# A two-layer recurrent backbone: the gating chain in two token units, scores among the projections, modulation rows by DMA

## The chip, the cores and the metric

The kernel runs on the 8 cores of one Trainium2 chip. Each core computes one element of the batch of 8, and the cores don't talk to each other. The metric is the device time in microseconds of the slowest core. A core has TensorE (PE, its weight loads PEld), VectorE (DVE), ScalarE (ACT), GpSimd (POOL) and SyncE (SP), which issues DMAs here. Matmul results lie in PSUM, 8 banks of 512 float32 columns (pb[0] to pb[7]).

## The reference

Layer 0 is a gated linear recurrence with 16 heads of 128 columns, in both directions over 256 context and 2048 latent tokens; layer 1 is a gated diagonal recurrence with a width-4 convolution.

```
def hgrn2_mixer(h_ctx, h_lat, w_in, lb, norm_g, w_out, need_ctx):
    def prep(hh):
        q, v, zf, zb, g = jnp.split(hh @ w_in, 5, axis=-1)
        q = jax.nn.silu(q.astype(F32))
        def forget(z):
            f = lb + (1.0 - lb) * jax.nn.sigmoid(z.astype(F32))
            return _heads(jnp.log(f)), _heads(1.0 - f)
        ...
    def readout(o, g):
        o = _rms(o.transpose(0, 2, 1, 3), norm_g.reshape(H, V)).reshape(B, T, H * V)
        return (o * jax.nn.silu(g.astype(F32))).astype(w_out.dtype) @ w_out
# per layer: h = rms(x, norm_g) * (1 + scale) + shift ; x = x + gate * mixer(h), with shift, scale, gate = silu(c) @ ada_w + ada_b
# layer 1: xb, g = h @ w_in ; xb = conv(xb) ; a, u from sigmoid gates of xb ; h = a * h + u both ways ; y = (hf + hb) * silu(g) @ w_out
```

## The kernel before

A core holds its 2304 tokens as 18 tiles of 128, in chunks of 64. After the normalization the layer-0 code (pe_heads, act_heads, dve_heads, pool_heads) runs 17 slots: in slot s it projects head s+1 (hp) and does the attention of head s (ha). Every engine has its own in-order program, and semaphores alone tie them together; the order is written out in these functions.

The projection of a head is 20 groups of 8 matmuls (pe_proj, L713): five token blocks (four of 512 and one of 256 columns) times q, forward gate, backward gate and g, into the banks pb[0] and pb[1] in turn. ACT evicts each with Silu or Tanh (L1066, L1070, L1075). Between the groups PE transposes K of head ha (pe_kt, L742), ACT copies the result (L1084), and PE multiplies it with the values (pe_M, L761); DVE carries the states on with 34 steps (dve_states, L1415, L1419), and GpSimd scales them (pool_states, L482). Then the gating chain of head hp runs in two token units, chunks 0 to 7 and 8 to 17: ACT Ln (L1098), DVE four scans (L1445 to L1451), GpSimd the ends of the chunks (pool_ends, L461 to L464), ACT four exps (L1104 to L1108), DVE Q and K (L1464, L1468). Beside it stands the attention of head ha: scores (L779 to L784) in nine units, masked by DVE (L1436), output blocks (L814 to L822), squares, their sum by PE (L833), the norm by ACT (Ln and exp, L1139, L1141) and the readout by DVE (L1476, L1479). One value unit (pe_v, L728) makes the values of two token tiles for the next pair of heads. In slots 0 to 7 PE also makes a piece of a modulation row (pe_wm, L672), which DVE copies and SP stores.

In the last slot SP loads the rows (sp_mod_rows, L295 to L301), DVE finishes them, and PE broadcasts them to 128 partitions in four groups of four float32 matmuls (pe_rows, L692), which ACT copies. Then pe_mid multiplies the gated heads with the output weights (L614; loaded by load_wo0, L439, while heads 0 to 13 come back by DMA, L328, and 14 and 15 stay in SBUF), adds the residual on DVE, normalizes and transposes (L624). A barrier ends layer 0. Layer 1 (pe_rg, act_rg, dve_rg) runs 16 slots: product (L892), centre tap by ACT (L1182), three taps by DVE (L1524, L1529), cast (L1190), gates (L919), scans.

## Time and profile before

| | us |
|---|---|
| median of three runs | 2191.45 |
| lowest, highest | 2187.61, 2304.79 |
| the profiled execution | 2190.97 |
| its span, slowest core (fastest) | 2189.4 (2175.5) |
| busy: PE, DVE, ACT, POOL | 1728.7, 1502.9, 1306.5, 421.3 |

The span goes from the first to the last instruction. An engine's busy time is an average over stages with different limits, so the time of a stage is read from who waits for whom in it. The granted clock is given as a share of 2.4 GHz; 0.50 is 1.2 GHz.

### The profile page before, as it was taken

How to read it: one execution, taken by the hardware profiler on the slowest of the kernel's cores; microseconds unless marked ns; L12 is line 12 of the kernel's file. 1: busy time of each engine (PE TensorE's matmuls, PEld its weight loads, DVE VectorE, ACT ScalarE, POOL GpSimd, SP SyncE). 2: the span in 40 equal slices, each digit the busy share in tenths (PEclk: the TensorE clock that was granted, in tenths of full speed). 3: DMA queues.
4: the chain of work that ended last, by engine and by line, in shares of the span. 5: the costliest groups of instructions: out<-in, count | busy, mean ns of one | idle time of the engine just before them, and what ended most of it. 6: DMA issues, size and time to landing. Idle time of an engine off the chain costs nothing.

```text
span 2189.4 us, 34541 instructions; the slowest of 8 cores (2175.5 to 2189.4 us)
## 1 busy us (share of the span) xinstructions
PE 1728.7 (79%) x10496; PEld 914.5 (42%) x10496; DVE 1502.9 (69%) x1824; ACT 1306.5 (60%) x1664; POOL 421.3 (19%) x860
## 2 busy tenths in 40 slices
PE   2768878888889887888888579976777777776787
PEld 1345545545555455554554334432232223232333
DVE  2735577557755676557765726644989999999786
ACT  2734555555554555555655323327899999998812
POOL 1012212221122112221122300000231323232000
PEclk9789989999899898998998559988889898988989
DMA  9212131223222112102110534612231323132436
GB/s 197 84 28 46 31 65 30 51 41 55 43 47 43 34 36 40 31 12 45 35 26 17 84 84 158 211 55 29 29 47 21 48 30 48 20 44 71 143 103 207
DMA packets 121699, 135.41 MB, mean 62 GB/s; under 512 B 98064, under 2 KB 98192, under 8 KB 117418
## 3 DMA queue, kind: packets, MB, share of 16 engines
q0 software_dynamic: 42208, 54.53, 16.5%
q1 hardware_dynamic: 76240, 70.28, 11.2%
q10 hardware_dynamic: 3072, 8.39, 1.2%
q8 instruction: 90, 1.47, 0.3%
q14 instruction: 89, 0.73, 0.1%
HBM read 155.82 MB, written 36.08 MB: 88 GB/s over the span
## 4 chain that ended last, share of the span: by engine, by line
PE 51%; issue 17%; DVE 15%; ACT 13%; POOLq 1%; POOL 1%; DVEq 1%; DMA 0%; ACTq 0%; SPq 0%
PE ps L713 20%; PE ps L614 6%; PE ps L631 5%; PE ps L728 3%; PE ps L892 3%; DVE arena L1571 2%; PE ps L919 2%; DVE arena L1451 2%; PE ps L902 2%; POOLq L422 1%; ACT arena L1206 1%; DVE arena L1449 1%; DVE arena L1524 1%; PE ps L692 1%; PE ps L742 1%
## 5 line engine op out<-in xcount | busy, mean ns | idle before, releaser
L713 PE MATMUL ps<-arena 128*128 128x512 bf16 (+1 forms) x2560 | 539.0, 364 | 8.2 <-ACT arena L1066 7.4
L713 PEld LDWEIGHTS ps<-arena 128*128 128x128 bf16 x2560 | 246.1, 99 | 248.3 <-issue 40.2
L1419 DVE SCALAR_TENSOR_TENSOR arena<-arena,small,ps 128x128 f32<-128x128 f32 x512 | 145.0, 342 | 212.2 <-PE ps L761 193.5
L482 POOL TENSOR_SCALAR arena<-arena,small 128x128 bf16<-128x128 f32 x544 | 196.0, 380 | 476.4 <-DVE arena L1415 246.6
L919 PE MATMUL ps<-arena 128*128 128x512 bf16 (+1 forms) x640 | 178.4, 401 | 62.8 <-ACT arena L1206 49.7
L892 PE MATMUL ps<-arena 128*128 128x512 bf16 (+1 forms) x640 | 155.5, 411 | 62.9 <-DVE arena L1529 61.5
L1075 ACT ACTIVATE arena<-ps 128x512 f32<-128x512 f32 (+1 forms) x160 | 88.8, 555 | 173.1 <-PE ps L713 172.4
L1206 ACT ACTIVATE arena<-ps,rgvh 128x512 f32<-128x512 f32 (+1 forms) x320 | 181.2, 657 | 13.6 <-PE ps L919 9.6
L728 PE MATMUL ps<-arena 128*128 128x256 bf16 x1152 | 171.8, 314 | 20.0 <-DVE arena L1427 20.0
L728 PEld LDWEIGHTS ps<-arena 128*128 128x128 bf16 x1152 | 123.4, 112 | 52.7 <-issue 22.0
L1524 DVE SCALAR_TENSOR_TENSOR arena<-ps,rgv,arena 128x2047 f32<-128x2047 f32 (+1 forms) x48 | 112.2, 2337 | 47.5 <-ACT arena L1182 47.5
L902 PE MATMUL ps<-arena 128*128 128x512 bf16 x512 | 121.3, 394 | 28.6 <-ACT arena L1219 28.2
L614 PE MATMUL ps<-arena 128*128 128x512 bf16 x576 | 129.2, 384 | 9.4 <-DMA arena<-o 9.4
L516 POOL TENSOR_TENSOR arena<-arena 128x2048 f32<-128x2048 f32 x14 | 63.4, 4529 | 371.3 <-DVE arena L1547 371.3
L919 PEld LDWEIGHTS ps<-arena 128*128 128x128 bf16 x640 | 54.2, 104 | 186.9 <-issue 178.7
L892 PEld LDWEIGHTS ps<-arena 128*128 128x128 bf16 x640 | 68.2, 108 | 151.4 <-issue 106.4
L1436 DVE TENSOR_TENSOR arena<-ps,mask 128x512 bf16<-128x512 f32 x144 | 93.9, 680 | 50.5 <-PE ps L784 50.3
L631 PE MATMUL ps<-arena 128*128 128x512 bf16 x512 | 117.3, 390 | 9.4 <-DVE arena L1385 6.5
L814 PE MATMUL ps<-arena 128*128 128x128 bf16 x288 | 73.0, 255 | 52.9 <-DVE arena L1436 49.3
L1571 DVE SCALAR_TENSOR_TENSOR arena<-arena 128x2304 f32<-128x2304 f32 x32 | 81.8, 2555 | 41.2 <-ACT arena L1242 41.2
L833 PE MATMUL ps<-arena,ones_bf 128*128 128x512 bf16 (+1 forms) x80 | 34.4, 430 | 94.0 <-ACT arena L1123 94.0
L1565 DVE SCALAR_TENSOR_TENSOR arena<-arena 128x2304 f32<-128x2304 f32 x32 | 95.3, 3014 | 6.8 <-ACT arena L1206 6.8
(170 smaller groups left out, 3295.8 us busy)
## 6 DMA issues: line engine op xcount, KB each, us to landing
arena<-hgw POOLq DMA_DIRECT2D x16, 1024.0 KB, 10.6
arena<-adaw POOLq DMA_DIRECT2D x12, 1024.0 KB, 10.4
arena<-x SPq DMA_DIRECT2D x4, 2048.0 KB, 36.4
arena<-rgw POOLq DMA_DIRECT2D x32, 256.0 KB, 7.1
arena<-x SPq DMA_DIRECT2D x16, 512.0 KB, 5.0
x<-arena SPq DMA_DIRECT2D x16, 512.0 KB, 3.0
arena<-x SPq DMA_DIRECT2D x64, 128.0 KB, 4.4
out<-arena ACTq DMA_DIRECT2D x64, 128.0 KB, 2.6
```

What stands on the lines that cost most here:

```text
L482: e.tensor_scalar(out=Sbf[di][:, n, :], in0=Tst[di][(j - 1) % 4], scalar1=RV[d][:, n:n + 1], scalar2=1.0, op0=ALU.mult, op1=ALU.mult).then ...
L614: mm = e.matmul(pb[k % 4], lhsT=lhs, rhs=wo0[:, ec, half * 512:(half + 1) * 512], start=(ec == 0), stop=(ec == 15))
L631: mm = e.matmul(bk, lhsT=lhs, rhs=wo1[:, ec, half * 512:(half + 1) * 512], start=(ec == ecs[0] and ec in (0, 14)), stop=(ec == ecs[-1] and ...
L713: mm = e.matmul(pb[k % 2][:, 0:sz], lhsT=wq[:, kc, i * 128:(i + 1) * 128], rhs=hT0[:, kc, s0:s0 + sz], start=(kc == 0), stop=(kc == 7))
L728: mm = e.matmul(pb[2][:, cc * 256:(cc + 1) * 256], lhsT=hT0[:, kc, n * 128:(n + 1) * 128], rhs=wv[:, kc, :], start=(kc == 0), stop=(kc == 7))
L892: mm = e.matmul(XL[:, s0:s0 + sz], lhsT=wx[c % 2][:, kc, :], rhs=hT1[:, kc, s0:s0 + sz], start=(kc == 0), stop=(kc == 7))
L902: mm = e.matmul(PU[u % 3], lhsT=wg[c % 2][:, kc, :], rhs=hT1[:, kc, 256 + s0:256 + s0 + sz], start=(kc == 0), stop=(kc == 7))
L919: mm = e.matmul(PU[u % 3][:, 0:sz], lhsT=axb[hh % 2][:, (axi * 2 + d) * 2 + ic, ao * 128:(ao + 1) * 128], rhs=xcb[hh % 2][:, ic, s0:s0 + s ...
L1206: e.activation(out=dst[:, s0:s0 + sz], in_=PU[u % 3][:, 0:sz], func=AF.Tanh, bias=rgvh[:, c, 2 * axi + d:2 * axi + d + 1], scale=0.5).then ...
L1419: e.scalar_tensor_tensor(out=t, in0=Tst[di][(j - 1) % 4], scalar=RV[d][:, n:n + 1], in1=src, op0=ALU.mult, op1=ALU.add).then_inc(v_T, 1)
L1524: mm = e.scalar_tensor_tensor(out=xc[:, 256 + lo:NT + hi], in0=XL[:, 256 + lo + sh:NT + hi + sh], scalar=cw, in1=xc[:, 256 + lo:NT + hi], ...
L1571: e.scalar_tensor_tensor(out=RT[i % 2], in0=RA[i % 3], scalar=1.0, in1=RT[i % 2], op0=ALU.add, op1=ALU.mult).then_inc(r_v, 1)
```

## The change

In the layer-0 code the gating chain of unit 0 moves into the projections: ACT takes Ln of unit 0 behind group 7 and the exps behind group 12, DVE scans and makes Q and K of unit 0 among the state steps. The ends of the chunks go from GpSimd to DVE (dve_ends). The nine score units and their masks move from the attention part to the transposes (KT_AT), with nine mask buffers instead of three and banks pb[6] and pb[7]; the state products stand at M_AT. Value units are spread over the slot. The token blocks are read out in another order (BO), the sums of squares use freed banks, and the finished output of a head goes to the buffer of Q. In slot -1 the first four value units stand among the projections and use four banks. The last modulation rows are gathered in slot 8 in 64 partitions, finished there by two DVE instructions, stored (frow), and loaded again in slot 15 by eight DMAs that write each row to all partitions; the float32 matmuls and their 16 copies go. pe_mid does 14 of 16 products of its first four units ahead of the last readout. In layer 1 the product, centre tap, taps and cast of the first two slots are split at column 1536.

```
-BO = [1, 0, 2, 3, 4]
+BO = [2, 0, 1, 4, 3]
 MODQ = [(0, 4), (0, 5), (1, 2), (1, 3), (1, 0), (1, 1), (1, 4), (1, 5)]
 SCU = [(b, cc) for b in BO for cc in range(0, TBS[b][1] // 128, 2)]
+MB = (2, 0, 1, 3)
+SCB = [(0, 1), (2, 3), (4, 5), (6, 7), (8,)]
 DIRS = ("f", "b")
+KT_AT = (5, 10, 14, 16, 18)
+M_AT = (7, 12, 15, 17)
...
+            for r in range(2):
+                ps = slice(64 * r, 64 * r + 64)
+                e.dma_start(out=mrows[ps, 0:3, :], in_=mrow_d[1][r].rearrange("(a q c) -> q a c", q=64, c=16)).then_inc(ld_mr, 16)
+                e.dma_start(out=mrows[ps, 3, :], in_=mrow_d[0][r, 2048:3072].rearrange("(q c) -> q c", c=16)).then_inc(ld_mr, 16)
+                e.dma_start(out=adbs[ps, 0:3, :], in_=rows_d[0, ROW_ADAB[1]:ROW_ADAB[1] + 3072].rearrange("(a q c) -> q a c", q=64, c=16)).then_inc(ld_mr, 16)
+                e.dma_start(out=adbs[ps, 3, :], in_=rows_d[0, ROW_ADAB[0] + 2048:ROW_ADAB[0] + 3072].rearrange("(q c) -> q c", c=16)).then_inc(ld_mr, 16)
+                e.dma_start(out=ngs[ps, :], in_=rows_d[0, ROW_NG[1]:ROW_NG[1] + 1024].rearrange("(q c) -> q c", c=16)).then_inc(ld_mr, 16)
+            e.wait_ge(f_add, 1)
+            e.wait_ge(f_gs, 1)
+            for r in range(2):
+                e.dma_start(out=frow_d[:, r].rearrange("a (q c) -> q a c", c=16), in_=mrows[64 * r:64 * r + 64]).then_inc(st_fr, 16)
...
             e.wait_ge(v_Q, 8 * NH)
-            e.wait_ge(g_ex, 8 * NH)
-            e.wait_ge(st_wm, 16 * 8)
...
+            e.wait_ge(v_ex, 8 * NH)
+            e.wait_ge(p_v, 72)
+            e.wait_ge(p_pj, 20 * NH)
+            e.wait_ge(st_fr, 32)
+            rows = [(frow_d[3, 1:2], gate0[1]), (frow_d[3, 0:1], gate0[0])]
+            for r in (1, 0):
+                rows += [(frow_d[1, r:r + 1], gs1[r]), (frow_d[0, r:r + 1], sh1[r])]
+            rows += [(frow_d[2, 0:1], gate1), (rows_d[:, ROW_FNG:ROW_FNG + 1024], fng)]
+            for src, dst in rows:
+                e.dma_start(out=dst, in_=src[0].partition_broadcast(128)).then_inc(ld_fin, 16)
...
         def pe_mid(e):
-            e.wait_ge(f_ev, 16)
             e.wait_ge(v_v, 72)
-            e.wait_ge(a_rl, 5 * NH)
-            e.wait_ge(v_P, 9 * NH)
+            e.wait_ge(v_wm, 8)
+            e.wait_ge(ld_wo0, 32)
+            for k in range(4):
+                if k % 2 == 0:
+                    e.wait_ge(ld_oa[k // 2], 16)
+                if k == 1:
+                    e.wait_ge(a_rl, 5 * NH - 2)
+                if k == 3:
+                    e.wait_ge(a_rl, 5 * NH - 1)
+                    e.wait_ge(v_ro, 5 * NH - 1)
+                pe_mid_part(e, k // 2, k % 2, range(14))
+            e.wait_ge(v_O, 5 * NH)
+            for k in range(4):
+                pe_mid_part(e, k // 2, k % 2, range(14, 16)).then_inc(q_mm, 1)
             for j in range(20):
-                if j < 18:
+                if 2 <= j < 18:
                     e.wait_ge(ld_oa[j % 4], 16 * (j // 4 + 1))
                     for half in range(2):
-                        k = 2 * j + half
-                        if k >= 4:
...
+                        e.wait_ge(q_gt, 2 * j + half - 3)
+                        pe_mid_part(e, j, half, range(16)).then_inc(q_mm, 1)
...
-        def pe_rows(e, b):
-            for k in range(4 * b, 4 * b + 4):
...
         def pe_heads(e):
             for s in range(-1, NH):
                 hp, ha = s + 1, s
-                for bi in range(5):
-                    for i in range(4):
...
+                vu = v_units(s)
+                for t in range(20):
+                    if hp < NH and (hp > 0 or t >= 12):
+                        pe_proj(e, hp, t // 4, t % 4)
+                    if ha < 0:
+                        if t in (13, 15, 17, 18):
+                            pe_v(e, 0, (13, 15, 17, 18).index(t), 0)
+                        continue
+                    if t in KT_AT:
+                        u = KT_AT.index(t)
+                        pe_kt(e, ha, u)
+                        for q in SCB[u]:
+                            pe_scores(e, ha, q)
+                    if t in M_AT:
+                        m = 2 * M_AT.index(t)
+                        pe_M(e, ha, m)
+                        pe_M(e, ha, m + 1)
+                    if t == 9:
+                        pe_vu(e, s, vu, 0)
+                    if t == 14:
+                        pe_vu(e, s, vu, 1)
+                    if t == 17 and ha < 8:
                         pe_wm(e, ha)
-                if ha >= 0:
-                    pe_M(e, ha, 8)
-                vu = v_units(s)
                 if ha < 0:
-                    for g, u in vu:
-                        pe_v(e, g, u)
+                    for u in range(4, 9):
+                        pe_v(e, 0, u, 0)
                     continue
-                for b in range(5):
-                    pe_attn_block(e, ha, b, vu)
-                    if ha == NH - 1 and b < 4:
-                        pe_rows(e, b)
+                pe_M(e, ha, 8)
+                pe_vu(e, s, vu, 2)
+                pe_out_block(e, ha, 0)
+                pe_out_block(e, ha, 1)
+                pe_out_block(e, ha, 2)
+                pe_ss(e, ha, 0)
+                pe_out_block(e, ha, 3)
+                pe_ss(e, ha, 1)
+                pe_out_block(e, ha, 4)
+                pe_vu(e, s, vu, 3)
+                pe_ss(e, ha, 2)
+                pe_ss(e, ha, 3)
+                pe_vu(e, s, vu, 4)
                 pe_ss(e, ha, 4)
...
+        def pe_x_head(e, c):
+            e.wait_ge(ld_wx[c % 2], 16 * (c // 2 + 1))
+            if c > 0:
+                e.wait_ge(r_ca, c)
+                e.wait_ge(r_cc, c)
+            pe_x_block(e, c, 0)
+            pe_x_block(e, c, 1)
+            if c > 0:
+                e.wait_ge(r_cl, c)
+            pe_x_block(e, c, 2).then_inc(r_xh, 1)
+
+        def pe_x_tail(e, c):
+            pe_x_block(e, c, 3)
+            pe_x_block(e, c, 4).then_inc(r_xl, 1)
...
         def act_heads(e):
             for s in range(-1, NH):
                 hp, ha = s + 1, s
-                for bi in range(5):
-                    for i in range(4):
...
+                for t in range(20):
+                    if hp < NH and (hp > 0 or t >= 12):
+                        act_evict(e, hp, t // 4, t % 4)
+                    if ha < 0:
+                        if t == 12:
+                            act_ln(e, 0, 0)
+                        if t == 16:
+                            act_exp(e, 0, 0)
+                        continue
+                    if t == 7 and hp < NH:
+                        act_ln(e, hp, 0)
+                    if t == 12 and hp < NH:
+                        act_exp(e, hp, 0)
+                    if t in KT_AT:
+                        act_kt(e, ha, KT_AT.index(t))
+                if ha < 0:
+                    act_ln(e, hp, 1)
+                    act_exp(e, hp, 1)
+                    act_rates(e, hp)
+                    continue
                 if hp < NH:
-                    act_ln(e, hp, 0)
                     act_ln(e, hp, 1)
-                if ha >= 0:
-                    act_sq(e, ha, 0)
...
+                act_sq(e, ha, 0)
+                act_sq(e, ha, 1)
+                act_rstd(e, ha, 0)
+                act_sq(e, ha, 2)
+                act_rstd(e, ha, 1)
+                act_sq(e, ha, 3)
+                act_rstd(e, ha, 2)
+                act_sq(e, ha, 4)
                 if hp < NH:
                     act_exp(e, hp, 1)
+                act_rstd(e, ha, 3)
+                act_rstd(e, ha, 4)
+                if hp < NH:
                     act_rates(e, hp)
-                if ha >= 0:
-                    if ha == NH - 1:
...
+        def act_cast_split(e):
+            e.wait_ge(r_ca, 2)
+            e.wait_ge(r_cc, 2)
+            e.copy(out=xcb[0][:, 1, 0:1024], in_=RX[1][:, 0:1024]).then_inc(r_xa, 1)
+            e.wait_ge(r_cl, 2)
+            e.copy(out=xcb[0][:, 1, 1024:NT], in_=RX[1][:, 1024:NT]).then_inc(r_xb, 1)
...
+                dve_mask(e, ha, 0)
+                dve_states(e, ha, range(0, 2))
+                if hp < NH:
+                    dve_scan(e, hp, 0)
+                    dve_ends(e, hp, 0)
+                dve_vu(e, vu, 0)
+                dve_mask(e, ha, 1)
+                dve_states(e, ha, range(2, 4))
+                dve_mask(e, ha, 2)
+                if hp < NH:
+                    dve_QK(e, hp, 0)
+                dve_vu(e, vu, 1)
+                dve_states(e, ha, range(4, 6))
+                dve_mask(e, ha, 3)
+                dve_states(e, ha, range(6, 8))
+                if ha < 8:
+                    dve_wm(e, ha)
+                elif ha == 8:
                     dve_rows(e)
-                for b in range(5):
-                    dve_mask(e, ha, b)
...
+                dve_mask(e, ha, 4)
+                dve_states(e, ha, range(8, 9))
+                dve_vu(e, vu, 2)
+                if hp == NH:
+                    for b in range(5):
+                        dve_readout(e, ha, b)
+                    continue
+                dve_scan(e, hp, 1)
+                dve_ends(e, hp, 1)
+                dve_vu(e, vu, 3)
+                dve_readout(e, ha, 0)
+                dve_readout(e, ha, 1)
+                dve_vu(e, vu, 4)
+                dve_QK(e, hp, 1)
+                dve_readout(e, ha, 2)
```

Engine ACT, slot 0, from the last evictions of head 1 to its exps; L1066, L1075 and L1070 evict, L1084 copies transposed K, L1098 is Ln, L1123 squares, L1104 to L1108 are the exps of unit 0. Before:

```order
L1066 ACTIVATE arena<-ps 128x256 [waits p_pj,v_Q]
L1075 ACTIVATE arena<-ps 128x2x2x64 [waits p_pj,v_K] x2
L1070 ACTIVATE arena<-ps 128x256 [waits p_pj]
L1084 COPY arena<-ps 128x2x256 [waits p_tr,p_M]
L1098 ACTIVATE arena<-arena,small 128x2048 [waits a_ev,st_wm,v_Q]
L1098 ACTIVATE arena<-arena,small 128x2560 [waits a_ev,p_wm,v_Q]
L1123 ACTIVATE arena<-ps 128x512 [waits p_o]
L1104 ACTIVATE arena<-arena 128x1024 [waits v_scan,g_ex]
L1105 ACTIVATE arena<-arena 128x1024
L1107 ACTIVATE arena<-arena 128x1024 [waits a_E]
L1108 ACTIVATE arena<-arena 128x1024
```

Both Ln stand behind all evictions, and the exps of unit 0 behind them. Now (L1129, L1138, L1133 evict, L1147 copies K, L1161 is Ln, L1167 to L1171 are exps):

```order
L1133 ACTIVATE arena<-ps 128x512 [waits p_pj]
L1161 ACTIVATE arena<-arena,small 128x2048 [waits a_ev,v_Q]
L1129 ACTIVATE arena<-ps 128x512 [waits p_pj,v_Q]
L1138 ACTIVATE arena<-ps 128x4x2x64 [waits p_pj,v_K] x2
L1147 COPY arena<-ps 128x1024 [waits p_tr]
L1133 ACTIVATE arena<-ps 128x512 [waits p_pj]
L1129 ACTIVATE arena<-ps 128x512 [waits p_pj,v_Q]
L1167 ACTIVATE arena<-arena 128x1024 [waits v_scan,v_ex]
L1168 ACTIVATE arena<-arena 128x1024
L1170 ACTIVATE arena<-arena 128x1024 [waits a_E]
L1171 ACTIVATE arena<-arena 128x1024
L1138 ACTIVATE arena<-ps 128x4x2x64 [waits p_pj,v_K] x2
```

Ln and the exps of unit 0 stand among the evictions now, the exps in front of the last three long evictions and the four short ones.

Engine DVE, the attention part of slot 0; L1436 masks, L1427 copies values, L1445 to L1451 scan, L1464 is Q and L1468 K. Before:

```order
L1436 TENSOR_TENSOR arena<-ps,mask 128x512 x2
L1427 CAST arena<-ps 128x512
L1445 SCALAR_TENSOR_TENSOR arena<-mk,arena 128x512
L1447 SCALAR_TENSOR_TENSOR arena<-mk,arena 128x512
L1449 SCALAR_TENSOR_TENSOR arena<-arena,mk 128x512
L1451 SCALAR_TENSOR_TENSOR arena<-arena,mk 128x512
L1436 TENSOR_TENSOR arena<-ps,mask 128x512 x2
L1427 CAST arena<-ps 128x512
L1445 SCALAR_TENSOR_TENSOR arena<-mk,arena 128x640
L1447 SCALAR_TENSOR_TENSOR arena<-mk,arena 128x640
L1449 SCALAR_TENSOR_TENSOR arena<-arena,mk 128x640
L1451 SCALAR_TENSOR_TENSOR arena<-arena,mk 128x640
```

The scans of both units follow each other with masks between, behind all state steps. Now, in the projection part of the same slot (L1506 state steps, L1545, L1547, L1534, L1536 scans, L1557 to L1560 chunk ends, L1514 value copies, L1522 masks, L1581 Q, L1590 K):

```order
L1557 TENSOR_TENSOR small<-arena 128x8
L1558 COPY small<-arena 128x8
L1559 TENSOR_TENSOR small<-arena 128x8
L1560 COPY small<-arena 128x8
L1514 CAST arena<-ps 128x512
L1522 TENSOR_TENSOR arena<-ps,mask 128x512 x2
L1506 SCALAR_TENSOR_TENSOR arena<-arena,small,ps 128x128 x8
L1522 TENSOR_TENSOR arena<-ps,mask 128x512 x2
L1581 SCALAR_TENSOR_TENSOR arena<-arena,small 128x8x64 x4
L1590 SCALAR_TENSOR_TENSOR arena<-arena 128x8x64 x4
L1514 CAST arena<-ps 128x512
L1506 SCALAR_TENSOR_TENSOR arena<-arena,small,ps 128x128 x8
```

Scans, Q and K of unit 0 stand between state steps, in front of the steps 4 and 5 that PE waits for.

## Rows read from the trace of the kernel before

**Rows 1.** Spans of the cores: the slowest one.

```profile
core 7: 2189.4 us, clock 0.875
```

**Rows 2.** The page, part 4: shares of the chain that ended last.

```profile
PE 51%; issue 17%; DVE 15%; ACT 13%; POOLq 1%; POOL 1%; DVEq 1%; DMA 0%; ACTq 0%; SPq 0%
```

**Rows 3.** Timeline of ACT: start us, us, engine, line, instruction, count.

```profile
162.70 1.28 ACT L1066 ACT_TABLE_LOAD   x1 [18.46 <-PE ps L713]
...
738.20 1.28 ACT L1066 ACT_TABLE_LOAD   x1 [2.63 <-PE ps L713]
...
1156.41 1.28 ACT L1066 ACT_TABLE_LOAD   x1 [2.59 <-PE ps L713]
...
1190.88 1.28 ACT L1098 ACT_TABLE_LOAD   x1
1192.18 2.10 ACT L1098 ACTIVATE arena<-arena,small 128x2048 f32<-128x2048 f32 x1
```

**Rows 4.** Windows: us, busy us (count) by engine, PEclk, DMA share, GB/s.

```profile
668.60:703.20 34.60, 33.55 (x220) 18.50 (x221) 14.90 (x42) 14.58 (x25) 10.71 (x31) 1.00 0.24 41
703.20:734.50 31.30, 21.60 (x214) 16.29 (x215) 27.90 (x37) 21.59 (x25) 5.34 (x20) 0.81 0.39 68
1200.00:1305.00 105.00, 63.35 (x347) 35.84 (x345) 53.59 (x92) 38.85 (x59) 24.19 (x48) 0.50 0.38 63
```

**Rows 5.** Chain of waits in head 7, then timeline of PE (last two).

```profile
672.24 0.45 PE ps L742 x8
672.68 3.45 PE ps L713 x16
...
696.08 1.82 PE ps L672 x8
...
734.53 9.57 PE ps L713 x32
...
709.25 0.19 PE L779 MATMUL ps<-arena 128*128 128x64 bf16 x1
...
710.05 1.92 PE L728 MATMUL ps<-arena 128*128 128x256 bf16 x16
```

**Rows 6.** Timelines of DVE, ACT and POOL in head 7.

```profile
692.27 2.16 DVE L1419 SCALAR_TENSOR_TENSOR arena<-arena,small,ps 128x128 f32<-128x128 f32 x8 [5.29 <-PE ps L761]
...
713.26 1.26 DVE L1436 TENSOR_TENSOR arena<-ps,mask 128x512 bf16<-128x512 f32 x2
...
715.04 1.48 DVE L1445 TENSOR_TENSOR_SCAN arena<-mk,arena 128x640 f32<-128x640 bf16 x1
...
722.36 2.73 DVE L1464 SCALAR_TENSOR_TENSOR arena<-arena,small 128x512 bf16<-128x512 f32 x4
...
721.58 1.27 ACT L1104 ACTIVATE arena<-arena 128x1280 f32<-128x1280 f32 x1 [1.47 <-POOL small L464]
...
732.31 0.60 ACT L1139 ACTIVATE arena<-ps 128x512 f32<-128x512 f32 x1 [1.04 <-PE ps L833]
...
713.56 0.21 POOL L461 TENSOR_TENSOR small<-arena 128x8 f32<-128x8 f32 x1 [7.38 <-DVE arena L1451]
```

**Rows 7.** Timeline of PE at the layer's end, then the output weights' DMA.

```profile
1250.46 7.19 PE L692 MATMUL ps<-arena,sel 2*128 2x512 f32 x8
...
1305.04 23.17 PE L614 MATMUL ps<-arena 128*128 128x512 bf16 x96 [9.37 <-DMA arena<-o]
...
DMA to landing us min/median/max: 17.1/23.1/29.1
```

**Rows 8.** Timelines at the start of both layers: PE, and last DVE.

```profile
135.82 3.40 PE L728 MATMUL ps<-arena 128*128 128x256 bf16 x16 [13.35 <-DVE arena L1427]
...
1448.20 10.32 PE L892 MATMUL ps<-arena 128*128 128x512 bf16 x40 [1.39 <-ACTq L267]
...
1491.76 3.57 PE L919 MATMUL ps<-arena 128*128 128x512 bf16 x8 [12.95 <-ACT arena L1190]
...
1461.00 2.35 DVE L1524 SCALAR_TENSOR_TENSOR arena<-ps,rgv,arena 128x2046 f32<-128x2046 f32 x1 [15.45 <-ACT arena L1182]
```

435 lines of the change are left out of this document (234 added, 201 removed).

## The prediction

> **What bounds the kernel now.** I read the spans of the cores first: the eight lie within 14 us at nearly one clock, so one core may stand for all [rows 1]. The chain of waits then gives PE half of the span, DVE 15% and ACT 13%, with 17% issue [rows 2]: no single engine sets the time, they take turns. The timeline of ACT shows the turns. ACT loads the table of the projections once a head and the table of the gating once a head; a head lasts 71.9 us where it also makes a modulation row ((738.20 - 162.70) / 8) and 69.7 where not ((1156.41 - 738.20) / 6) [rows 3]. The windows of head 7 split it. In its first 34.6 us PE is busy for 33.6 and DVE for 14.9; in the next 31.3 us DVE is busy for 27.9 and the mean granted clock falls to 0.81 [rows 4]. Projections leave DVE idle, then gating and attention leave PE half idle. Whatever overlaps the two pays, until one engine's own sum or a chain between them takes over. Past the last projection comes a stretch of 105 us at a granted clock of 0.50, the 1.2 GHz level, in which PE broadcasts modulation rows in float32 [rows 4, 7].
>
> **One head in the new order.** Time counts from the load of the projections' table. Unit prices, from start to next start [rows 5]: a projection group of 8 matmuls 1.73 us (16 in 3.45), a short one (half the columns) 0.9, a transpose block or a pair of state products 0.45, a score unit 0.4 (two in 0.8), a value unit 1.75, a modulation row 1.82. PE has two banks for projections, so group k+2 waits for the eviction of group k.
>
> **PE.** The first eviction is out at 1.9. To the last group PE then has 14 long groups (24.2), 4 short (3.6), transposes (2.0), state products (1.8), 9 score units (3.6), two value units (3.5) and the modulation row (1.8): 40.5, so 42.4.
>
> **ACT** now leaves the evictions twice. At group 7 it loads a table, takes Ln of unit 0 and loads back: 1.28 + 2.0 + 1.28 + 0.6 = 5.2 us [rows 3, 6]. PE holds groups 8 and 9, a state pair and a value unit meanwhile, 5.7 us: hidden, and if the value unit weren't there 1.2 us would show. At group 12 it is 1.28 + 4 x 1.0 + 1.28 + 0.6 = 7.2 us against 6.9 us of PE work, plus the time to reach it: I take a stall of 0.8.
>
> **DVE** in the same stretch has masks (4 x 1.2), state steps (four of 2.2), scans of unit 0 (4 x 1.12, four fifths of unit 1's), its Q and K (2.7 + 2.5), two value copies and eight state-end copies: some 27 us, inside 40 [rows 6]. But Q and K of unit 0 stand in front of state steps 4 and 5, and the state products of pair 6 and 7 wait for these: a stall of 0.8. The last group ends at 44.0.
>
> **The tail** is a chain: eviction 0.6, table 1.28, Ln of unit 1 2.5 (48.4), its scans 4 x 1.38 (53.9), the state ends on DVE. GpSimd pays 0.2 us for each [rows 6]; no row shows them on DVE, whose smallest step here is 0.27 us for 128 columns, so between 0.1 and 0.3 each; I take 0.15, by that step less its columns: 54.5. Meanwhile ACT has five squares and three of the five norms, one step and two steps of 0.5 to 0.6 [rows 6], to 54.8, so the four exps end at 59.5; two norms and the rates follow to 61.6, where the next load comes. Groups 0 and 1 of the next head are done before that, even at the low clock (6.9 us from 56). DVE ends K of unit 1 at 64.6, 3.0 into the next head, whose first transposes want it at 8.8: the slack is 5.8.
>
> So 61.6 with a modulation row and 59.9 without. I add 1.1 us for a dozen handoffs, 0.3 for the row's store in front of Ln, and 1.3 for the clock: at 734.53 four groups took 9.57 us where 6.9 is the price, a loss of 2.7 in every second head [rows 5], and the new tail leaves PE nearly as idle. That gives 64.3 and 62.3. The bounds are 60 (none of it) and 68 (each of four waits on other engines costs another microsecond). Fourteen heads: 8 x 64.3 + 6 x 62.3 = 888 against 993.7, **-106**.
>
> **The table loads.** In the rows a load takes 1.28 us and the next activation starts 0.02 us behind it [rows 3]; four more in a head are 5.1 us of ACT. The Trainium skill (ScalarE: Activation LUTs, What ACT_TABLE_LOAD costs) puts a switch at 1283 ns plus a drain of about 1380 ns and advises to batch by set, which speaks against this change. By its figure both detours would outgrow their cover by about 2.3 us more each, an estimate of some 70 us over the layer. The rows show the first part and not the second, so trace and page differ here.
>
> **Slot 14's projections** are 34.5 us today (1156.41 to 1190.88) and hold scores now, but no value units and no row: 44.0 + 0.6 - 3.5 - 1.8 = 39.3, **+5**.
>
> **The start.** Today PE waits 13.4 us in the value units behind the scans, and the first eviction of slot 0 comes with the load at 162.70 [rows 3, 8]. Now four value units stand between the last projections (7.0 us more PE), Ln and exp of unit 0 are among them, and the tail is the chain above: last group 128.7, Ln 133, scans 138.5, exps 144, load 144.5. **-18**.
>
> **The end of the layer.** From the load at 1190.88 to the first product of the output projection at 1305.04 are 114.2 us [rows 3, 7]. In them stand four groups of float32 row broadcasts, 7.2 us of PE each and with their copies some 10; and the output rows are fetched only when all is over (9.4 us of wait). Both go: the rows come by DMA broadcast, the fetch is issued after the last state product. What is left, counted from the last projection: K of head 15 at 19.5, three readouts of head 14, two DVE steps of 0.65 each, to 23.3, five rounds of masks and state steps (1.2 + 2.2 each) to 41, output blocks at the low clock (1.8 each, 16 matmuls at twice 0.45 for 8) and the norms to 52; then PE starts the output projection at once, on the 14 stored heads, while the last readouts run. 52 for 114, **-62**. Cover to check: the 2 x 2 MB weight load was 29.1 us on its way [rows 7]; issued at 11 it is there at 40, and with 4 MB of broadcast rows beside it at 45 to 55. That is the next thing late, worth 0 to 8 us. The products stay 7.35 us a tile (32 matmuls and 8 transposes).
>
> **The recurrent layer** needs 43.6 us from its first product to its first gate: product 10.3, centre tap 2.5, three other taps of 2.35 + 0.4 (8.1), then the same for slot 1 with a cast, 22.7, all in a row [rows 8]. Split at column 1536, two thirds of the width, the head part is 7.0 + 1.6 + 5.6, its tail taps 2.9 more, then one block 1.9, the centre 1.6 with 0.5 of a cast in front, head taps 5.6, tail taps 2.9, rest of the cast 1.3: 30.9. **-13**, between -9 and -14. All later slots keep their order and shift with it.
>
> Edits with one answer: the output goes to Q's buffer, the nine mask buffers, and the block order cost nothing, since they only free waits; the gather of 64-byte pieces for the rows lies beside slot 8 (some ten DMAs with 35 us to land), at most 3 us once.
>
> **Sum.** The profiled execution took 2190.97 us, its span 2189.4, and the median of three runs is 2191.45, so they stand for each other. -106 + 5 - 18 - 62 - 13 = -194, and 2191 - 194 = **1997 us**.
>
> **Rivals.**
>
> A. *The engines queue behind each other's in-order waits.* PE waits for a state step, DVE for an Ln, ACT for a scan. For it: ACT and PE had no such crossing before, and the two covers above have margins of 0.5 and -0.3 us. Against it: waits on one engine start where others have slack. At 68 to 75 us a head, 14 x 8 more on average, it gives 2060 to 2150; I take 2090.
>
> B. *The end waits for DMA.* Weights, broadcast rows and first tiles compete: +8 to +15, 2005 to 2012, inside the range.
>
> C. *The tail is better than walked*: clock kept, handoffs hidden, 60 us a head: -42, and 1955.
>
> D. *Slower than before.* ACT's detour for exp waits for scans that DVE can't start because masks and state steps wait for PE, which waits for ACT's evictions. Then each of these pieces stands bare in every head: three masks 3.6, scans and ends 5.1, Q and K 5.2, value copies 1.2, Ln and exp with four loads 11: 26 us, 87.7 a head. 15 x (87.7 - 70.6) = +257, less 93 from start, end and recurrent layer: 2355. It decides from 76.8 us a head (70.6 + 93 / 15), that is when 15 of the 26 us show. For it: DVE's share of 89% in the second part of a head today; against: its whole work is 48 us of 62.
>
> E. *The change doesn't overlap*: the instruction orders show the gating rows among the evictions and the scores among the products, so this is only D.
>
> F. *A load costs twice its row inside the stream of evictions*: 2 x 1.28 more in a detour, less the margins 2.1 and 2.6, 4.7 us in 15 heads: +70, 2067. Nothing in the rows speaks for it; the drain of the Trainium skill (ScalarE: Activation LUTs, What ACT_TABLE_LOAD costs) would do about this.
>
> **How the numbers follow.** Forecast 0.62, B 0.10, C 0.08, A 0.12, F 0.03, D 0.03, other 0.02. The time is the forecast's. The range takes C and the bounds of a head below (14 x -3, and -8 elsewhere: 1950) and above 14 x 4.5 and 8 elsewhere: 2065. About what a measurement can tell from no change is 2%, 2147 to 2235: faster 0.94, same 0.03, slower 0.03.
>
> **What would show it.** Table loads at six per head with 1.28 us each, heads of 62 to 64 us between the first ones, PE idle of about a microsecond at groups 10 and 15, K of unit 1 before the first transposes, no float32 matmul after the first 60 us, the first product of the output projection within 55 us of the last load of Ln, and the first gate 31 us after the first product of the recurrent layer. I am wrong if heads exceed 68 us, if a detour of ACT shows as a PE wait of over 2 us, or if that projection waits for its weights.

## The result, and the profile after

The changed kernel takes 2031.6 us (median of 4 runs, 2028.9 to 2039.4). Its time over that of the kernel before is 0.9285, 95% interval 0.9239 to 0.933, about 157 us less. In some executions the cores of one die show a lower granted clock and take longer; all times and ratios here leave these out. The forecast was 1997 us, 194 us less, so 35 us of the gain did not come; the time lies inside the range. Beside the rows of before, the profile of one execution (2031.68 us) gives this table, read on its slowest core.

| stretch | before, us | after, us | difference | forecast |
|---|---|---|---|---|
| from the start to the first load of slot 0 | 162.70 | 142.42 | -20.3 | -18 |
| the eight heads with a modulation row | 575.5 | 522.95 | -52.6 | -61 |
| the six without | 418.2 | 380.54 | -37.7 | -45 |
| projections of slot 14 | 34.5 | 43.5 | +9.0 | +5 |
| last load of Ln to first product of the output projection | 114.2 | 67.7 | -46.5 | -62 |
| from there to the first product of the recurrent layer | 143.2 | 144.0 | +0.8 | 0 |
| from there to the first gate | 43.6 | 29.8 | -13.8 | -13 |
| the rest | 697.6 | 699.2 | +1.6 | 0 |

The rows are read as [rows 1, 3, 7, 8] were. A single core can be off by a few us in a row. Over the eight cores the first load of slot 0 comes at 142.4 to 146.9 us (159.3 to 163.0 before), the fourteen heads last 898.7 to 903.5, the projections of slot 14 43.5 on four cores and 45.0 to 45.6 on the others. The rest behind the first gate lasts 690 to 691 us on six cores and 698 to 699 on two, of which this one is one (695 to 699 before). The slowest core by its span:

```profile
core 4: 2030.1 us, clock 0.916
```

The chain of the page, to set beside [rows 2]: PE has lost 9 points, ACT has won 6, and DMA has gone from 0 to 2%.

```profile
PE 42%; ACT 19%; issue 18%; DVE 16%; DMA 2%; POOLq 1%; DVEq 1%; POOL 1%; ACTq 0%; SPq 0%
```

The timeline of ACT in a head without a modulation row (slot 11; start us, duration us, engine, line): six loads of 1.28 us where [rows 3] have two, and the first activation behind a load starts 0.01 to 0.02 us later.

```profile
858.80 1.28 ACT L1129 ACT_TABLE_LOAD   x1
...
873.49 1.28 ACT L1161 ACT_TABLE_LOAD   x1
874.79 2.10 ACT L1161 ACTIVATE arena<-arena,small 128x2048 f32<-128x2048 f32 x1
876.90 1.28 ACT L1129 ACT_TABLE_LOAD   x1
878.20 0.60 ACT L1129 ACTIVATE arena<-ps 128x512 f32<-128x512 f32 x1
...
886.30 1.28 ACT L1167 ACT_TABLE_LOAD   x1
...
894.34 1.28 ACT L1133 ACT_TABLE_LOAD   x1 [0.78 <-PE ps L725]
...
902.94 1.28 ACT L1161 ACT_TABLE_LOAD   x1
...
921.03 1.28 ACT L1129 ACT_TABLE_LOAD   x1
```

Read as intervals, a head is 14.69 to the detour for Ln, 3.41 to the load back, 9.40 to the load for exp, 8.04 to the next, 8.60 to Ln of unit 1 and 17.5 for the tail (18.1 in this slot). These recur to a few hundredths in most heads and on all eight cores. Three things vary: with a modulation row the fifth is 10.3 to 10.9 (12.5 and 12.9 in slots 0 and 7); in seven of the fourteen heads the first is 16.4 to 17.1; and in slot 8 alone ACT waits for a store:

```profile
714.18 1.28 ACT L1161 ACT_TABLE_LOAD   x1 [3.12 <-DMA frow<-arena]
```

The windows of slot 11 answer to those of [rows 4] (columns as there):

```profile
858.80:902.94 44.14, 41.07 (x331) 24.67 (x329) 33.27 (x71) 27.15 (x36) 10.36 (x30) 1.00 0.04 9
902.94:921.03 18.09, 14.04 (x117) 8.97 (x115) 14.66 (x22) 16.37 (x23) 3.74 (x11) 0.81 0.67 118
```

In the first 44 us PE is now busy for 41 at full clock and DVE for 33; the stretch that leaves PE partly idle has shrunk from 31.3 us (21.6 busy) to 18.1 (14.0 busy).

At the layer's end the timeline of PE shows the one wait that is new and large, and the timeline of SP what stands in front of the fetch that it waits for (start, duration of the issue, line):

```profile
1157.13 3.19 PE L621 MATMUL ps<-arena 128*128 128x512 bf16 x8 [18.39 <-DMA arena<-o]
```

```profile
1109.25 3.64 SPq L328 DMA_DIRECT2D arena<-frow  x7
1112.93 0.67 SPq L328 DMA_DIRECT2D arena<-rows  x1
1126.60 0.32 SPq L362 DMA_DIRECT2D arena<-o  x1
```

PE is done with the head at 1138.7 and stands idle until 1157.1 for a fetch of 448 KB that has been 30.4 us on its way. The median in [rows 7] for 2 MB of weights was 23.1. On the eight cores this wait is between 13.4 and 18.8 us. The last broadcast row went out on the same queue at 1112.93 and landed at 1155.5, 1.5 us ahead of the fetch; its time on the way was:

```profile
DMA to landing us min/median/max: 42.6/42.6/42.6
```

The weights were in earlier: they went out at 1100.6 and 1101.2, took 16.9 and 32.2 us, and so were complete at 1133.4, 43.9 us behind the last load of Ln.

### The profile page after: what moved, and what is told of

Same layout as the page of the kernel before. It is cut to its first block, busy times and chain, and to the rows that moved or that the text cites. A ratio compares the mean times of both kernels' runs of the same rounds, so it can differ in the third digit from the quotient of the medians.

```text
span 2030.1 us, 34759 instructions; the slowest of 8 cores (2015.4 to 2030.1 us)
## 1 busy us (share of the span) xinstructions
PE 1636.1 (81%) x10464; PEld 862.4 (42%) x10464; DVE 1511.2 (74%) x1957; ACT 1366.4 (67%) x1715; POOL 389.0 (19%) x732
## 3 DMA queue, kind: packets, MB, share of 16 engines
q1 hardware_dynamic: 79224, 74.50, 12.9%
## 4 chain that ended last, share of the span: by engine, by line
PE 42%; ACT 19%; issue 18%; DVE 16%; DMA 2%; POOLq 1%; DVEq 1%; POOL 1%; ACTq 0%; SPq 0%
PE ps L725 18%; PE ps L621 5%; PE ps L663 5%; PE ps L928 3%; ACT arena L1292 3%; PE ps L987 2%; PE ps L964 2%; ACT arena L1161 2%; DVE arena L1581 2%; DMA arena<-o 2%; DVE arena L1750 2%; ACT L1129 2%; POOLq L456 1%; DVE arena L1590 1%; DVE arena L1506 1%
## 5 line engine op out<-in xcount | busy, mean ns | idle before, releaser
L725 PE MATMUL ps<-arena 128*128 128x512 bf16 (+1 forms) x2560 | 557.8, 371 | 56.9 <-ACT arena L1129 52.7
L725 PEld LDWEIGHTS ps<-arena 128*128 128x128 bf16 x2560 | 245.3, 100 | 315.8 <-issue 109.8
L504 POOL TENSOR_SCALAR arena<-arena,small 128x128 bf16<-128x128 f32 x544 | 190.6, 371 | 561.9 <-DVE arena L1506 303.8
L987 PE MATMUL ps<-arena 128*128 128x512 bf16 (+1 forms) x640 | 177.1, 397 | 55.2 <-ACT arena L1292 50.9
L928 PE MATMUL ps<-arena 128*128 128x512 bf16 (+1 forms) x640 | 153.1, 406 | 59.7 <-DVE arena L1677 56.8
L1138 ACT ACTIVATE arena<-ps 128x512 f32<-128x512 f32 (+1 forms) x160 | 86.4, 551 | 168.1 <-PE ps L725 166.3
L1506 DVE SCALAR_TENSOR_TENSOR arena<-arena,small,ps 128x128 f32<-128x128 f32 x512 | 144.4, 342 | 38.4 <-PE ps L777 35.1
L1522 DVE TENSOR_TENSOR arena<-ps,mask 128x512 bf16<-128x512 f32 x144 | 93.1, 684 | 95.8 <-PE ps L804 95.6
L745 PE MATMUL ps<-arena 128*128 128x256 bf16 x1152 | 142.1, 279 | 15.2 <-DVE arena L1514 15.2
L621 PE MATMUL ps<-arena 128*128 128x512 bf16 x576 | 128.2, 382 | 19.3 <-DMA arena<-o 18.7
L987 PEld LDWEIGHTS ps<-arena 128*128 128x128 bf16 x640 | 53.5, 104 | 180.1 <-issue 172.0
L928 PEld LDWEIGHTS ps<-arena 128*128 128x128 bf16 x640 | 67.5, 107 | 145.8 <-issue 99.2
L745 PEld LDWEIGHTS ps<-arena 128*128 128x128 bf16 x1152 | 111.7, 100 | 35.7 <-issue 16.6
L1750 DVE SCALAR_TENSOR_TENSOR arena<-arena 128x2304 f32<-128x2304 f32 x32 | 81.8, 2555 | 43.5 <-ACT arena L1333 43.5
L1672 DVE SCALAR_TENSOR_TENSOR arena<-ps,rgv,arena 128x2047 f32<-128x2047 f32 (+1 forms) x42 | 98.1, 2336 | 16.9 <-ACT arena L1251 16.9
L1581 DVE SCALAR_TENSOR_TENSOR arena<-arena,small 128x512 bf16<-128x512 f32 (+1 forms) x128 | 95.9, 811 | 5.1 <-ACT arena L1168 4.8
L1545 DVE TENSOR_TENSOR_SCAN arena<-mk,arena 128x512 f32<-128x512 bf16 (+1 forms) x32 | 43.5, 1358 | 69.6 <-ACT arena L1161 69.6
```

Of the source, the lines that this page charges most:

```text
L504: e.tensor_scalar(out=Sbf[di][:, n, :], in0=Tst[di][(j - 1) % 4], scalar1=RV[d][:, n:n + 1], scalar2=1.0, op0=ALU.mult, op1=ALU.mult).then ...
L621: mm = e.matmul(pb[MB[k % 4]], lhsT=lhs, rhs=wo0[:, ec, half * 512:(half + 1) * 512], start=(ec == 0), stop=(ec == 15))
L725: mm = e.matmul(pb[k % 2][:, 0:sz], lhsT=wq[:, kc, i * 128:(i + 1) * 128], rhs=hT0[:, kc, s0:s0 + sz], start=(kc == 0), stop=(kc == 7))
L745: mm = e.matmul(v_bank(k)[:, cc * 256:(cc + 1) * 256], lhsT=hT0[:, kc, n * 128:(n + 1) * 128], rhs=wv[:, kc, :], start=(kc == 0), stop=(kc ...
L928: mm = e.matmul(XL[:, s0:s0 + sz], lhsT=wx[c % 2][:, kc, :], rhs=hT1[:, kc, s0:s0 + sz], start=(kc == 0), stop=(kc == 7))
L987: mm = e.matmul(PU[u % 3][:, 0:sz], lhsT=axb[hh % 2][:, (axi * 2 + d) * 2 + ic, ao * 128:(ao + 1) * 128], rhs=xcb[hh % 2][:, ic, s0:s0 + s ...
```

## The experiments

Twelve kernels, all made from the changed one, which is what each is compared with here (0.9285 of before, 2031.6 us). The kernel before was measured again beside each group of them and took 2194 to 2195 us, where it took 2187.6 and 2191.5 beside the changed one. A difference of total times between the groups can therefore be off by about 5 us; the ratios leave this out, and parts of a run are compared in the traces.

**1. Is it the place of the broadcast rows in SP's queue?**

```diff
 def sp_fin_rows(e):                 # 8 rows of 512 KB ahead of the first fetch
     rows = [(frow_d[3, 1:2], gate0[1]), (frow_d[3, 0:1], gate0[0])]
-    ... gs1, sh1 (4 rows), gate1, fng
 def sp_mid(e):
     for j in range(18):
         ... fetch of tile j
+        sp_late_rows(e, j)          # j=0, 1: two rows of gs1 and sh1 each; j=4: gate1, fng
```

> The changed kernel, with six of the eight broadcast rows (3 of 4 MB) issued behind the first fetches of stored heads and not ahead of them. Theory (the fetch stands in the queue behind the rows): today it is 30.4 us on its way, from 1126.6 to 1157.0, and PE is idle for 18.7 us in front of the output projection. With 1 MB ahead of it it lands within about 10 us, as the 11.2 us of the kernel before, the first output product comes 48 to 52 us behind the last load of Ln (now 67.7) and the run takes 2012 to 2018 us (ratio to the changed kernel 0.990 to 0.993; to the kernel before 0.918 to 0.922). Rival 1 (the bytes of the 4 MB weight load hold it up, wherever the rows stand): the fetch stays over 20 us and at most 5 us are gained. Rival 2 (the wait moves): the rows now come late for the first normalised tile, the wait is seen in DVE's step with that row and the total stays within 5 us of 2032.

Ratio to before 0.9234 (0.9194 to 0.9275), the two runs at 2026.5 and 2026.7 us. That is 5 us less, but the intervals overlap, so the total alone does not show a gain. The first product does come 49.8 us behind the last load of Ln (1144.03 - 1094.24), with no wait for data. But the timeline of PE shows two waits behind it:

```profile
1154.68 16.52 PE L625 MATMUL ps<-arena 128*128 128x512 bf16 x67 [4.45 <-DMA arena<-o]
...
1189.59 8.69 PE L625 MATMUL ps<-arena 128*128 128x512 bf16 x32 [2.70 <-DMA arena<-o]
```

From the last load of Ln to the recurrent layer it is 202.9 us for 211.7. So the stretch has gained 8.8 us, about half of the 18.4; the rest was only moved. The first fetch took 10.8 us, close to the 10 expected, so its place behind the rows is what made it late. The three fetches behind it still took 19.7, 26.0 and 27.5 us; in the changed kernel all four take 30.2 to 30.7.

**2. The rows on ACT's queue.** The same eight DMAs, issued by ACT at the start of slot 15 (`sp_fin_rows` is called from `act_heads`).

> The changed kernel with the eight broadcast rows issued on ACT's DMA queue, at the same point of the program, and not on SP's in front of the fetches of stored heads. If the place in SP's queue is what held the first fetch for 30 us, it now lands in about 11 us, the wait of 18.7 us in front of the output projection falls below 8 and the run takes 2018 to 2026. If the bytes are (4 MB of rows beside 4 MB of weights), the fetch still takes over 20 us and the run stays within 5 us of 2032.

2022.8 and 2034.2 us, ratio 0.9258 (0.9207 to 0.9308): not to be told from no change. Both expectations were half right. The first product starts at 50.7 us without a wait, as the first fetch, with no rows ahead of it in its queue, takes 9.1 us; but now the timeline of DVE has the wait, for the last of the broadcast rows:

```profile
1169.52 0.69 DVE L1441 TENSOR_TENSOR arena<-ps,arena 128x512 f32<-128x512 f32 x1 [21.61 <-DMA arena<-rows]
```

From the last load of Ln to the recurrent layer it is 209.1 us, 2.6 less than in the changed kernel. While rows and fetches are both under way the 16 DMA engines of the core have little time left: their busy share between 1140 and 1180 is 0.93 here and 0.99 in the first experiment. Whichever comes first, the other one pays.

**3. Weights earlier as well.** In slot 14 GpSimd's rates stood ahead of the weight load in its queue and waited for the ends of unit 1.

```diff
 def pool_heads(e):
+    if s == NH - 2: load_wo0(e)
     if hp < NH: pool_rates(e, hp)
-    if s == NH - 2: load_wo0(e)
```

> Six broadcast rows behind the first fetches as in the first experiment, and the 4 MB weight load ahead of the rates on GpSimd, where it goes out at about 1091 and not at 1100.6. Theory (the bytes in front of the first tiles set the start of the output projection: the first experiment and the one on ACT's queue only changed who comes last): the weights are in 9 us earlier, the two waits of 7.1 us for stored heads that were left in the first experiment fall below 3, and the run takes 2014 to 2021 us. Rival (something else is last there): no more than the first experiment gave, 2023 to 2029.

2019.5 to 2023.5 us in four runs, ratio 0.9216 (0.9202 to 0.923). The weights go out at 1094.8 (last load of Ln 1092.95), 1.9 behind it and not 11.1. From the last load of Ln to the recurrent layer it is 199.7 us, 3.2 less than in the first experiment. This is the fastest version of the study, 11 us better than the changed kernel (15 by the ratios, whose intervals do not meet) and 174 us better than before. Against the first experiment it is 6 us by the times and 4 by the ratios, whose intervals overlap. The waits left are 5.8 us, not under 3.

**4. The recurrent layer's first loads held back.** `pool_first` waits for `q_mm` 12 on top of it.

> The same, and the first loads of the recurrent layer (four DMAs, 1.3 MB, issued at 1129 to 1132 beside the first fetches) held back until six tiles of the output projection are made; they are first needed 150 us later. Theory (bytes again): 1.3 MB less among the first fetches, 2 to 4 us less than without it, 2011 to 2018. Rival: no difference to it within 2 us.

2027.3 to 2031.4 us, ratio 0.9257 (0.9243 to 0.927): 9 us worse than without it, which neither side expected. PE now waits five times for stored heads, 11.5 us in all; the last four waits lie at 1185 to 1232, around and behind the 1.3 MB that go out at 1194. My reading, argued and not tested: in the ramp PE could not be fed anyway, while a steady tile's fetch has only the 7.35 us of the tile in front of it.

**5. and 6. What the two overlaps in a head are worth.** The first kernel takes gating out of the stream of projections, the second scores.

```diff
 # act_heads (5): in the loop           # pe_heads (6): in the loop
-    if t == 7: act_ln(e, hp, 0)       -    for q in SCB[u]: pe_scores(e, ha, q)
-    if t == 12: act_exp(e, hp, 0)      # behind it
 # behind it                            +    for q in range(9): pe_scores(e, ha, q)
+    act_ln(e, hp, 0)                   # dve_heads: dve_mask likewise
+    ... act_exp(e, hp, 0)
 # dve_heads: scans, ends, Q, K likewise
```

> The changed kernel with the gating of unit 0 (Ln, scans, ends, exps, Q and K) moved back behind the projections, in front of unit 1's; scores stay among the projections. Two table loads a head are left of six. Theory by the walk of the tail: last eviction 2 us earlier (no detours), Ln 2.0 + 2.5, scans 5.1 + 5.9 with ends to 1 us later than that, exps of unit 0 beside the scans of unit 1, next load about 64 us behind the last one, and K of unit 1 some 9 us into the next head, where the first transposes want it: 64 to 66 us a head without a modulation row (61.6 now), 2070 to 2090 us in all. Rival (the gating overlap is the whole gain of the heads): heads go back to 69 to 72 us, 2120 to 2160.

2080.9 to 2086.2 us, ratio 0.9495 (0.9461 to 0.9529), +50. The total lies inside the first expectation. Heads are 68.6 us with a modulation row and 68.1 without; the latter was to be 64 to 66, and 69 to 72 by the rival, so it lies between them and nearer to the rival. Its windows of slot 11:

```profile
896.04:939.07 43.03, 40.99 (x324) 24.88 (x325) 24.97 (x57) 16.46 (x26) 10.72 (x31) 0.96 0.04 9
939.07:964.29 25.22, 15.41 (x120) 10.21 (x117) 21.93 (x34) 22.14 (x27) 3.39 (x10) 0.86 0.47 84
```

Without both detours, four loads, Ln and four exps, the stream is 43.0 us long, with them 44.1. But this compares a stream at a mean clock of 0.96 with one at 1.00. Between 898 and 902 us the granted clock is 0.55 to 0.60 here and 1.00 in the same groups of the changed kernel, and the fourth eviction comes 7.49 us behind the first load for 5.80. ACT's timeline, here and in the changed kernel:

```profile
903.53 0.60 ACT L1133 ACTIVATE arena<-ps 128x512 bf16<-128x512 f32 x1 [1.41 <-PE ps L725]
```

```profile
864.60 0.60 ACT L1133 ACTIVATE arena<-ps 128x512 bf16<-128x512 f32 x1 [1.13 <-PE ps L725]
```

From that eviction on, at full clock in both, it is 35.5 us to the load of Ln for 38.3. So eleven us of ACT (four loads 5.1, Ln 2.1, four exps 4.2), with DVE's scans, Q and K that go with them, cost 2.8 us, and not the 1.1 that the whole stream seems to say. The tail is 25.2 for 17.5; I had walked 22 and missed that ACT's exps of unit 0, whose scans are done at 947.3, stand in ACT's queue behind the last squares and start at 953.23 only (ACT waits 2.1 us there for a sum of squares of PE).

> The changed kernel with the scores and masks of a head moved back behind its projections and states; the gating of unit 0 stays among the projections. Theory: 3.6 us of PE leave the stream, 5.8 us of DVE enter the tail, but 4.4 us of them lie beside the table load and Ln of unit 1; the scans start 2 to 3 us later, and a head is between 1 us shorter and 3 us longer: 2020 to 2075 us in all. Rival (each piece of DVE in the tail stands bare): 5.8 us a head, 2110 to 2125.

2107 to 2118 us, ratio 0.9614 (0.9569 to 0.9658), about +75: a miss, beyond my range and close to the rival. The timeline of DVE in the tail, where Ln of unit 1 is loaded at 954.58 and done at 958.4:

```profile
955.27 1.29 DVE L1522 TENSOR_TENSOR arena<-ps,mask 128x512 bf16<-128x512 f32 x2
...
961.51 0.69 DVE L1522 TENSOR_TENSOR arena<-ps,mask 128x512 bf16<-128x512 f32 x1 [0.35 <-PE ps L804]
965.03 0.69 DVE L1514 CAST arena<-ps 128x512 bf16<-128x512 f32 x1 [2.83 <-PE ps L745]
965.69 1.49 DVE L1545 TENSOR_TENSOR_SCAN arena<-mk,arena 128x640 f32<-128x640 bf16 x1
```

Scans start 11.1 us behind the load, not 4.5. The masks are hidden only until 958.4. What I had not counted is that a value unit on PE now stands behind the scores, at low clock, and its copy in front of the scans on DVE.

**7. Both behind.**

> The changed kernel with both put back: gating of unit 0 and scores with their masks stand behind the projections again, in two token units still. Gating alone behind made heads of 68.2 us, scores alone heads of 68.3 to 71, against 61.7 and 65.4. If the two overlaps are worth the same whatever the other does, the sum is 53 + 80 us and the run takes 2150 to 2175. If each of them only lifts a chain that the other lifts as well, the heads come to those of the kernel before (69.7 and 71.9 us) and the run takes 2110 to 2130.

2128.6 to 2137.0 us, ratio 0.9735 (0.971 to 0.976), +101. Heads are 71.8 us with a modulation row and 69.8 without, those of the kernel before, except for slot 13, which takes 77.8 on this core at a mean granted clock of 0.79 in its projections. That makes (1148.85 - 147.32) = 1001.5 us for fourteen, where before has 993.7. So what else was changed in a head brings nothing by itself, and the overlaps are not additive: 50 + 75 alone, 101 together. The total is 2129 to 2137 where I gave 2110 to 2130 for this case; the long head accounts for 8 us on this core.

**8. One more detour.**

```diff
 for t in range(20):
     act_evict(e, hp, t // 4, t % 4)
+    if t == 3: e.activation(out=ss_t[:, 4:5], in_=mk64[:, 1:2], func=AF.Ln)
```

> The changed kernel with one more detour of ACT in each head: after the fourth eviction it takes Ln of a single number into an unused cell, so that it loads the table of Ln and then loads back, 2.6 us and 0.2 for the step, where PE has only its two banks as cover. Theory (a load costs its row of 1.28 us and nothing more, and ACT is idle for over half of the projections anyway): PE shows 0.3 to 1 us more idle in a head, 2035 to 2050 us in all. Rival (a load inside the stream costs twice its row): 2.8 us more a head, 2070 to 2085.

2031.5 to 2037.1 us, ratio 0.9277 (0.925 to 0.9305): no difference to the changed kernel. Its timeline of ACT:

```profile
805.74 1.28 ACT L1219 ACT_TABLE_LOAD   x1
807.03 0.20 ACT L1219 ACTIVATE small<-mk 128x1 f32<-128x1 bf16 x1
807.24 1.28 ACT L1129 ACT_TABLE_LOAD   x1
808.54 0.60 ACT L1129 ACTIVATE arena<-ps 128x512 f32<-128x512 f32 x1
```

Every load costs its 1.28 us and the next step starts 0.01 to 0.02 us later. The fourteen heads last 904.3 us, for 903.5: 28 more loads in their streams (30 in the kernel) are free. The price of twice its row is refuted.

**9. The value unit as cover.** `if t == 9: pe_vu(e, s, vu, 0)` becomes `if t == 3`.

> The changed kernel with the value unit that stands between projection groups 9 and 10, inside ACT's detour for Ln, moved to between groups 3 and 4. PE does the same work. Theory (the value unit is what covers the detour, and slot 14 was not shorter because it has none): PE waits 1.7 us longer for the eviction of group 8 and a head is that much longer, 2050 to 2060 us in all. Rival (the detour has cover enough): no change, 2027 to 2037.

One run, 2066.1 us, so without an interval; the fourteen heads last 941.8 us, for 903.5. The timelines of PE at group 10, first of this kernel, then of the changed one:

```profile
847.25 1.89 PE L725 MATMUL ps<-arena 128*128 128x512 bf16 x8 [2.42 <-ACT arena L1129]
```

```profile
876.35 1.91 PE L745 MATMUL ps<-arena 128*128 128x256 bf16 x16
878.94 1.89 PE L725 MATMUL ps<-arena 128*128 128x512 bf16 x8 [0.68 <-ACT arena L1129]
```

The wait grows by 1.74 us, the length of the value unit: it is the cover. A head is 2.7 us longer. The rest is clock: the first interval is 18.1 or more in eleven of fourteen heads, where 14.7 + 1.7 would be 16.4, and the interval behind the Ln detour is 10.9 to 11.2 for 9.4 in seven (in slot 0 at a mean clock of 0.85).

**10. and 11. Is it idle time of PE that the clock falls after?** Filler products at the border of two heads.

> The changed kernel plus filler products on PE, which write a free bank and are never read: 12 ahead of the last sum of squares of a head, where PE is idle for about 3 us, and 8 between the second and third projection group of the next head, where it waits 0.9 to 3.9 us for ACT's table. Theory (the granted clock falls because PE is idle around the border of two heads, and this costs some 18 us over the layer, 1.3 a head): the clock stays at 1.00, heads come down to 61.6 us without and 63.6 with a modulation row, and the run takes 2010 to 2020 us. Rival (the fall has nothing to do with this idle time, or the filler only takes its place): the filler stands in front of real products, 0.8 to 3.4 us at the border of each of 14 heads, and the run is 10 to 45 us slower than the changed kernel.

2051.5 to 2054.2 us, ratio 0.9353 (0.9326 to 0.938): 20 us slower by the times, 15 by the ratios. In this kernel the filler waits for a copy of DVE, so PE was idle in front of it as well, and the test decides nothing on the clock. In the second kernel the 14 products at the border wait only for a free bank:

```diff
+    e.wait_ge(a_rl, 5 * ha + 2)     # a bank that is free
+    for i in range(14): e.matmul(pb[1], lhsT=ones_bf, rhs=hT0[:, i % 8, 0:512])
     pe_ss(e, ha, 4)
```

> The filler again, without the wait that spoilt the first one: 14 filler products (3 us) ahead of the last sum of squares go to a bank that has been free for long, so they start at once where PE is idle for 3.3 us; 8 more stand as before between the second and third projection group. If PE's idle time at the border of two heads is what the clock falls after, it now stays at 1.00, heads are 61.6 and 63.6 us and the run takes 2012 to 2022 us. If the clock falls all the same, or the filler of 1.7 us delays the third group (1.1 us a head in the first try), heads are 62.7 to 66 and the run takes 2030 to 2055.

2045.9 to 2055.3 us, ratio 0.9345 (0.9323 to 0.9368), about 14 us slower. The mean clock rises (0.924 to 0.931 by core, for 0.916 to 0.918). The same stretch, with a border of two heads in it (at 537.8 and 532.4), first with filler, then of the changed kernel:

```profile
530.00:555.00 25.00, 22.72 (x128) 10.92 (x130) 17.25 (x34) 16.86 (x23) 4.10 (x12) 1.00 0.60 98
```

```profile
530.00:555.00 25.00, 20.40 (x119) 10.13 (x118) 14.79 (x26) 14.82 (x21) 3.35 (x9) 0.93 0.40 72
```

So at this border, where PE is kept busy, the clock stays. At other borders it still fell, as before 856 us:

```profile
851.00:858.00 7.00, 4.75 (x23) 3.02 (x25) 5.96 (x13) 6.55 (x8) 0.55 (x3) 0.76 0.24 52
```

There PE had been idle for 2.7 us in front of a value unit, in a place without filler. The value unit then takes 3.0 us for 1.9, at a clock of 0.50 between 854 and 856; the filler starts behind it, at 856.3, the last sum of squares comes at 859.5, and the tail of three such heads is 19.6 to 20.1 us. So the two borders fit the idle time as the cause; they are two places and no proof for all. Heads take 908 us for 903.5: what the clock gives back the filler eats. The other 9 us lie outside the fourteen heads of the profiled core, 3 of them in a longer wait for stored heads (21.5 us). Whether a smaller filler would win was not tried.

**12. The recurrent layer's first two slots whole again.**

> The changed kernel with the first two slots of the recurrent layer whole again, as in the kernel before. Theory (all later slots shift with the first gate): the first gate comes 43.6 us behind the first product and not 29.8, and the run takes 2043 to 2047 us. Rival (a later wait takes the shift up): less than 5 us slower, 2032 to 2037.

2046.4 and 2047.9 us, ratio 0.9335 (0.9316 to 0.9354), +15 to +16 by the times and 11 by the ratios. First gate 43.4 us behind the first product, as in [rows 8]. From the first product to the end it is 736.1 to 742.5 us on the eight cores, for 719.3 to 729.0 in the changed kernel, 16.6 between the medians. The theory holds; nothing later takes the shift up.

## Why the prediction was right and where it was wrong

**The direction and the mechanism** held: evictions, gating and scores overlap, and the run is 7% faster. 160 of 194 us came, all from the places named. The three terms that missed make up the 35 us on the profiled core.

**The end of the layer: +15.5.** The step that failed is "then PE starts the output projection at once". PE waited 18.4 us for the fetch of the stored heads, and the first product came at 67.7 us and not at 52. I had DMA in front of it only as a rival, 8 to 15 us on top, with one chance in ten. Its mechanism came true, at 15.5 us on top. The walk to 52 us was good by itself: without the wait PE was free at 49.3, and the first three experiments reach 49.8 to 50.7. What I checked as cover was the weight load, and that was in at 43.9, in time; what was late was the small fetch of stored heads, issued behind 4 MB of broadcast rows. I had weighed those 4 MB against the weights and not against the fetch behind them on SP. Experiments 1 and 2 show that the place in SP's queue made this fetch late, 9.1 to 10.8 us with at most 1 MB of rows ahead of it and 30.4 with 4 MB. They also show that order is not all: the wait moves in part to the second tile or to DVE. With the weights earlier the stretch is 3.2 us shorter still. That the bytes set what remains is argued from these three and from a DMA share of 0.95 during the 30.4 us; no run took bytes away, and experiment 4, which moved 1.3 MB out of this stretch, was slower.

**The heads: +15.8 of 888.** Three parts, by the intervals of ACT. The stream and tail without clock losses are 63.6 and 61.6 us; I had 63.0 and 61.0, handoffs included. That is 8.7 us. Slot 8 has 3.1 us for the store of the finished rows ahead of Ln, which I had named ("at most 3 us once") and left out of the sum, and its tail is 1.6 longer. The clock was given 1.3 us a head, 18.2 in all, and took 18.7. Seven first intervals are longer by 1.7 to 2.4, at a mean clock of 0.80 to 0.90 and never 1.00, as the windows of slots 0 and 1 show:

```profile
142.42:159.51 17.09, 15.06 (x83) 7.09 (x84) 5.44 (x10) 6.85 (x11) 0.54 (x2) 0.80 0.34 62
210.30:225.00 14.70, 13.56 (x88) 6.73 (x86) 9.30 (x16) 6.86 (x11) 0.59 (x1) 1.00 0.50 84
```

In slots 0, 7 and 12 the last groups ran partly at the lower level too, 1.5 to 2.2 us each, as here around the modulation row of slot 7 (PEclk 0.70); in front of it PE, waiting twice for a state step, was busy for 1.2 of the 3.0 us from 638 to 641:

```profile
640.40:646.00 5.60, 5.47 (x34) 2.62 (x35) 3.92 (x11) 0.50 (x2) 3.62 (x11) 0.70 0.00 0
```

A few us are left in single heads. The size of that term was right; only its spread over heads of 61.6 to 67.9 us misses the "heads of 62 to 64 us" of my list.

**Slot 14: +4.** The step that failed: I subtracted two value units and the modulation row, 5.3 us, from a stream with detours. The first four intervals are those of other heads, the fifth is 8.0 for 8.6, although PE has less to do; instead it waits at group 10, where slot 11 has 0.68:

```profile
1066.05 1.89 PE L725 MATMUL ps<-arena 128*128 128x512 bf16 x8 [2.43 <-ACT arena L1129]
```

Work that covers a wait saves nothing when it goes. My own walk of the Ln detour had said that without the value unit 1.2 us would show, and I did not use it here; it was 1.75 more. By my own list a detour that shows as a PE wait of over 2 us is a sign of being wrong, and in this slot it came. Experiment 9 shows the same from the other side.

**What held by its numbers.** Both detours: PE waits 0.68 us at group 10; I had the Ln detour hidden with 0.5 to spare, and 0.8 of stall at the exp detour, where slot 11 has none. Pair 6 and 7 of the states: 0.82 and 0.65 for a stall of 0.8. State ends on DVE: a start every 0.09 us, 0.35 for four, where I took 0.15 each. The start: 142.4 for 144.5, and 142.4 to 146.9 over the cores. Recurrent layer: -13.8 for -13, confirmed by experiment 12. K of unit 1 before the first transposes: PE has no wait there in any head before the last.

Two small slips in the working changed nothing that matters: the four exps behind a step that ends at 54.8 end at 59.8 and not 59.5, and rival A's 14 x 8 us make 2109 and not 2090.

**The rivals.** A (in-order waits, 68 us and more a head): no; the heads are 64.5 on average, but experiments 5 and 6 show that half an overlap gives just its numbers, 68 to 70. B: its mechanism came true, but for a fetch and not for the weights; its time of 2005 to 2012 us did not, since the heads were long as well. C: no. D and E: no; experiment 7 is what E would have been, and its 2133 us is far from the 2355 that I had put there. F, that a load in the stream costs twice its row: refuted by experiment 8. The drain of some 1380 ns that the Trainium skill (ScalarE: Activation LUTs, What ACT_TABLE_LOAD costs) adds to a switch does not show in these rows; its 1283 ns for the load do.

## What to carry to other kernels

Count what an engine's absence costs in the bank-limited stream of its partner, not how long it is absent: 11 us of ACT cost 2.8, because PE had other work between two projection groups, and moving one piece of that work by six groups added 1.7 us to PE's wait and 2.7 us to a head. Compare two streams only at the same granted clock. Do not subtract work that stands under a wait. When a fetch decides a start, add up all bytes that are on their way at that moment, whatever queue they stand in, and look for a large load that waits behind an unrelated step.

## What the runs showed that I had not expected

- Thirty more table loads change nothing (904.3 for 903.5 us), and the load back from exp comes only at the first Silu, since the evictions between run under the table already loaded.
- A fetch of 448 KB takes 30.4 us behind 4 MB of rows and beside the last of the weights and the first loads of the recurrent layer, and 4.6 us (median) over all tiles.
- Delaying four loads that are not needed for another 100 us and more made the kernel 9 us slower (2030 for 2021).
- A modulation row of eight products took 1.89 us in slot 4 and 3.49 in slot 7, with the granted clock at 1.00 and 0.70; the first two groups of a head took 3.6 or 6.3 us in the same way.
